# A new plan of ScalarE's order by three pairs of table sets, with the second x load and the seventh tile's last sums moved later

**Profile.** The page is one execution under the profiler, slowest core; times in us unless marked ns, Lnnn a source line. Parts: engine busy times, 40 slices in busy tenths (PEclk is TensorE's granted clock), DMA queues, the critical chain, the costliest instruction groups (busy, mean ns, idle before and its releaser), DMA issues.

```text
span 2140.8 us, 34475 instructions; the slowest of 8 cores (2136.3 to 2140.8 us)
## 1 busy us (share of the span) xinstructions
PE 2046.9 (96%) x10164; PEld 974.1 (46%) x10362; DVE 969.5 (45%) x1563; ACT 1042.3 (49%) x1419; POOL 569.2 (27%) x602
## 2 busy tenths in 40 slices
PE   6769999899999999999999999999999999999998
PEld 2334444344444444444444444444444444444446
DVE  3564465334642366234652366423663246622413
ACT  3763487326752378314872258523684138721111
POOL 3111111001042350514323162412505134021600
PEclk9889999999999999999999999999999999999999
DMA  9999999877755547555485545755565554655467
GB/s 189 206 203 192 241 205 191 221 171 178 195 156 151 155 136 208 151 156 148 138 219 145 158 137 156 204 150 156 138 184 174 155 152 136 178 145 159 134 190 227
DMA packets 210849, 368.66 MB, mean 172 GB/s; under 512 B 22896, under 2 KB 45808, under 8 KB 210672
## 3 DMA queue, kind: packets, MB, share of 16 engines
q1 hardware_dynamic: 188160, 328.05, 54.5%
q0 software_dynamic: 20880, 36.32, 12.6%
q10 hardware_dynamic: 1632, 2.10, 0.4%
HBM read 349.60 MB, written 53.08 MB: 188 GB/s over the span
## 4 chain that ended last, share of the span: by engine, by line
PE 86%; DVE 4%; issue 3%; DMA 3%; ACT 2%; POOL 1%; DVEq 0%; SPq 0%; ACTq 0%; POOLq 0%
PE psa L993 76%; PE psa L1029 3%; PE psa L1030 2%; DVE ba L1476 1%; DMA fa<-xT 1%; PE psa L1057 1%; DMA wsc<-wr 1%; PE psa L1072 1%; PE psa L1080 1%; PE psa L1082 1%; PE psa L1141 0%; PE psa L1093 0%; DMA wr<-wpk 0%; DVE fa L1419 0%; POOL fa L1590 0%
## 5 line engine op out<-in xcount | busy, mean ns | idle before, releaser
L993 PE MATMUL psa<-ba,wr 128*128 128x512 bf16 (+1 forms) x7371 | 1632.3, 375 | 28.0 <-DVE ba L1469 4.7
L993 PEld LDWEIGHTS psa<-ba,wr 128*128 128x128 bf16 x7532 | 732.4, 98 | 843.4 <-issue 40.7
L1264 ACT ACTIVATE fa<-psa 128x512 f32<-128x512 f32 x128 | 76.4, 597 | 335.5 <-PE psa L993 321.3
L1590 POOL TENSOR_TENSOR fa<-fa 128x512 f32<-128x512 f32 x136 | 155.3, 1142 | 291.7 <-DVE fa L1447 155.7
L1487 DVE TENSOR_TENSOR ba<-psa,fa 128x512 bf16<-128x512 f32 x176 | 120.5, 689 | 226.3 <-PE psa L993 178.0
L1441 DVE SCALAR_TENSOR_TENSOR fa<-fa,psa 128x512 f32<-128x512 f32 x128 | 88.0, 687 | 275.7 <-PE psa L993 259.0
L1269 ACT ACTIVATE fa<-psa 128x512 f32<-128x512 f32 x176 | 104.9, 597 | 159.2 <-PE psa L993 155.6
L1329 POOL TENSOR_TENSOR ba<-fa 128x512 bf16<-128x512 f32 x48 | 62.7, 1307 | 341.5 <-ACT fa L1220 248.0
L1364 POOL TENSOR_TENSOR fa<-fa 128x512 bf16<-128x512 f32 x48 | 62.7, 1306 | 322.1 <-DVE fa L1441 322.1
L1419 DVE SCALAR_TENSOR_TENSOR fa<-fa,psa 128x128 f32<-128x128 f32 x256 | 88.6, 346 | 101.3 <-PE psa L1072 81.4
L1385 DVE TENSOR_TENSOR_SCAN fa<-ba,fa 128x512 f32<-128x512 bf16 (+1 forms) x64 | 83.4, 1303 | 87.5 <-ACT fa L1214 87.5
(11 more groups left out here) (132 smaller groups left out, 1894.9 us busy)
## 6 DMA issues: line engine op xcount, KB each, us to landing
wr<-wsc SPq DMA_DIRECT2D x906, 256.0 KB, 2.8
wr<-wpk POOLq DMA_DIRECT2D x68, 256.0 KB, 12.1
wsc<-wr SPq DMA_DIRECT2D x68, 256.0 KB, 10.1
fa<-wpk POOLq DMA_DIRECT2D x60, 256.0 KB, 10.8
wsc<-fa SPq DMA_DIRECT2D x60, 256.0 KB, 10.6
fa<-xT SPq DMA_DIRECT2D x7, 2048.0 KB, 14.3
outT<-fa SPq DMA_DIRECT2D x7, 2048.0 KB, 12.0
wr<-wsc SPq DMA_DIRECT2D x64, 192.0 KB, 2.4
```

The costliest lines, as they stand in the source:

```text
L993: last = e.matmul(out[:, 0:b - a], lhsT=w.ap(k * 128, (k + 1) * 128), rhs=s.ap(a, b), start=start and k == 0, stop=stop and k == len(src) - 1)
L1264: e.activation(out=gate[i % 2].ap(0, n), in_=ps[BANK[stage, t, i]][:, 0:n], func=AF.Tanh, scale=0.5).then_inc(done, 1)
L1590: e.tensor_tensor(out=(SQB if p else SQA).ap(0, n), in0=x[kc].ap(0, n), in1=x[kc].ap(0, n), op=ALU.mult).then_inc(ps_ok[k], 1)
```

**Timings so far.**

- median of 3 runs: 2145.97 us (2144.44 to 2306.67)
- profiled execution, its time: 2142.66 us
- its span, slowest core: 2140.8 us (cores 2136.3 to 2140.8)
- PE (TensorE matmul) busy: 2046.9 us, 96%
- ACT (ScalarE) busy: 1042.3 us, 49%
- DVE (VectorE) busy: 969.5 us, 45%
- POOL (GpSimd) busy: 569.2 us, 27%
- granted TensorE clock, mean of the cores: 0.989 to 0.991

**Task.**

```python
u = rmsnorm(h, norm_mix_g)
q_pre, f_pre, i_pre, og_pre, xp, ga, gb = split(u @ w_in)
# branch A: recurrence over chunks, 8 heads; f = lb + (1-lb)*sigmoid(f_pre)
q, lg, k, v = silu(q_pre), log(f), 1 - f, i_pre
b = cumsum(lg)                       # per chunk; the state decays by exp(b)
o = (q*exp(b)) @ state + masked((q*exp(b)) (k*exp(-b))^T) @ v
ya = (rmsnorm_per_head(o) * sigmoid(og_pre)) @ w_br_hgrn
# branch B: trailing means over 2, 4, 8, 16 tokens
yb = pool_mixer(xp) @ w_br_pool
h = h + (sigmoid(ga)*ya + sigmoid(gb)*yb) @ w_out
u2 = rmsnorm(h, norm_ffn_g)
h = h + (silu(u2 @ w_ffn_gate) * (u2 @ w_ffn_up)) @ w_ffn_down
out = rmsnorm(h, final_norm_g)
```

**Change tried.** The model of ScalarE's tables knew two states, "t" and "e". Now it knows the functions tanh, exp, silu and ln, and three resident pairs: (tanh, exp), (silu, tanh) and (ln, exp); a function costs a switch only where it is not in the resident pair. The `hold`, which keeps ScalarE from switching between a head's `ln` and its `eb`, is 6.0 us in tile 0 in place of 2.5 us, and stays 2.5 us after it. The load of the third x tile (index 2) is issued 12 us after the 22nd up projection of tile 0 in place of the 16th. The sums of squares of tile 6's final norm wait in the model for the `u2` of tile 7. The step GP (the pooling branch's grouped projection) is not placed while a group of three down-projection steps is open.

```diff
-X1_AFTER, X2_AFTER = ("O", 0, 5), ("FU", 0, 15)
+X1_AFTER, X2_AFTER = ("O", 0, 5), ("FU", 0, 21)
...
+TABLES = {"tanh": ("tanh", "exp"), "exp": ("tanh", "exp"), "silu": ("silu", "tanh"), "ln": ("ln", "exp")}
...
-        return "a", 0.55, 2.0, "t", [("F", t, i)] + free
+        return "a", 0.55, 2.0, "tanh", [("F", t, i)] + free
     if kind == "qs":
-        return "a", 0.55, 3.0, "t", [("Q", t, i), ("th", t, i)]
+        return "a", 0.55, 3.0, "silu", [("Q", t, i), ("th", t, i)]
     if kind == "thg":
-        return "a", 0.55, 3.5, "t", [("OG", t, i)] + back("osb", t, i, 3)
+        return "a", 0.55, 3.5, "tanh", [("OG", t, i)] + back("osb", t, i, 3)
     if kind == "ln":
-        return "a", 0.77, 1.0, "e", [("th", t, i)]
+        return "a", 0.77, 1.0, "ln", [("th", t, i)]
     if kind == "en":
-        return "a", 0.67, 0.0, "e", [("scan", t, i)]
+        return "a", 0.67, 0.0, "exp", [("scan", t, i)]
...
-        self.table, self.hold = "t", False
+        self.table, self.hold = ("ln", "exp"), 0.0
...
-                    if table and table != self.table and eng == "a":
-                        if due - 1.5 + (2.5 if self.hold else 0.0) > now:
+                    if table and table not in self.table and eng == "a":
+                        if due - 1.5 + self.hold > now:
                             continue
                         cost = 1.3
...
             if eng == "a" and table:
-                self.table = table
-                self.hold = key[0] == "ln" or (self.hold and key[0] != "eb")
+                if table not in self.table:
+                    self.table = TABLES[table]
+                self.hold = (2.5 if key[1] else 6.0) if key[0] == "ln" else 0.0 if key[0] == "eb" else self.hold
...
+    def down_open(self, t):
+
+        return any(("D", t, 3 * j) in self.start and ("D", t, 3 * j + 2) not in self.start for j in range(8))
...
-                self.expect("s" + kind, t, k, self.summed if k == 0 else self.last_norm if k in (6, 13) else ())
+                late = [("u2", LAST, 7)] if (kind, t) == ("N3", LAST - 1) else []
+                self.expect("s" + kind, t, k, self.summed + late if k == 0 else self.last_norm if k in (6, 13) else ())
...
+            while kind == "GP" and work and p.down_open(m - 1):
+                fill(1)
             p.put(kind, m, i)
```

More of the change, by code:

```diff
@@ L164, in planned @@
             [("OP", t - 1, 7)] if t else all_of("pl", 0, 4) + all_of("hl", 0, 4) if i == 1 else []
-        return "a", 0.55, 2.0, "t", [("F", t, i)] + free
+        return "a", 0.55, 2.0, "tanh", [("F", t, i)] + free
     if kind == "qs":
-        return "a", 0.55, 3.0, "t", [("Q", t, i), ("th", t, i)]
+        return "a", 0.55, 3.0, "silu", [("Q", t, i), ("th", t, i)]
     if kind == "thg":
-        return "a", 0.55, 3.5, "t", [("OG", t, i)] + back("osb", t, i, 3)
+        return "a", 0.55, 3.5, "tanh", [("OG", t, i)] + back("osb", t, i, 3)
     if kind == "ln":
-        return "a", 0.77, 1.0, "e", [("th", t, i)]
+        return "a", 0.77, 1.0, "ln", [("th", t, i)]
     if kind == "en":
-        return "a", 0.67, 0.0, "e", [("scan", t, i)]
+        return "a", 0.67, 0.0, "exp", [("scan", t, i)]
     if kind == "eb":
-        return "a", 0.58, 0.0, "e", [("en", t, i)]
+        return "a", 0.58, 0.0, "exp", [("en", t, i)]
     if kind == "sq":
@@ L178, in planned @@
     if kind == "rl":
-        return "a", 0.55, 2.0, "e", [("PN", t, i)] + back("go", t, i, 2)
+        return "a", 0.55, 2.0, "ln", [("PN", t, i)] + back("go", t, i, 2)
     if kind == "rs":
-        return "a", 0.58, 2.0, "e", [("rl", t, i)]
+        return "a", 0.58, 2.0, "exp", [("rl", t, i)]
     if kind == "vc":
@@ L190, in planned @@
         free = first if i < 2 else [("mx", t, i - 2)]
-        return "a", 0.55, 2.5, "t", ([("GB", t, i)] if kind == "tb" else [("GA", t, i), ("tb", t, i)]) + free
+        return "a", 0.55, 2.5, "tanh", ([("GB", t, i)] if kind == "tb" else [("GA", t, i), ("tb", t, i)]) + free
     if kind == "sl":
-        return "a", 0.55, 2.5, "t", [("FG", t, i)] + back("ac", t, i, 2, NFC)
+        return "a", 0.55, 2.5, "silu", [("FG", t, i)] + back("ac", t, i, 2, NFC)
     if kind in ("lN1", "lN2", "lN3"):
@@ L196, in planned @@
         prev = {"N1": "u", "N2": "u2", "N3": "fin"}[kind[1:]]
-        return "a", 0.55, 1.0, "e", [(kind[1:], t, g * i + k) for k in range(g)] + (all_of(prev, t - 1) if t and i == 0 else [])
+        return "a", 0.55, 1.0, "ln", [(kind[1:], t, g * i + k) for k in range(g)] + (all_of(prev, t - 1) if t and i == 0 else [])
     if kind in ("rN1", "rN2", "rN3"):
-        return "a", 0.58, 1.0, "e", [("l" + kind[1:], t, i)]
+        return "a", 0.58, 1.0, "exp", [("l" + kind[1:], t, i)]
     if kind in ("qN1", "qN2", "qN3"):
```

**Predicted.** TensorE was taken to set the pace from the second tile on, so the change could act only in tile 0's heads. The sum was 2146 - 5 - 2 + 1 = 2140 us, between 2128 and 2149.

**After the run.** The edit hardly moved the run time (-0.25%).

The changed kernel took 2139.26 us and the kernel before 2146.34 us (medians of 8 runs each on one chip). The ratio is 0.9975, with a 95% interval from 0.9965 to 0.9986: faster by a quarter of a per cent. Disturbed executions are left out of the ratio.

What follows compares the result with a forecast made beforehand.

Steps and rivals of the forecast that it cites:

- Tile 0's heads, 5 us forecast: In tile 0's heads, where ScalarE's steps lie in chains PE waits for, the longer hold gains 5 us in the end.
- five table loads that would vanish ahead of `en`: In tile 0's heads, the longer hold removes most of five loads ahead of the exponential, 5 x 1.28 = 6.4 us.
- a later silu: In tile 0's heads, silu and the gate's tanh come later by up to some microseconds, and silu also feeds KA.
- TensorE's longest wait, 10.0 us: In tile 0's heads, PE waits 10.0 us for the mask times KA's result and the state, ends of the heads' chains.
- The wait for the masked scores: In tile 0's heads, PE waits 4.9 us for the masked scores, also an end of the heads' chains.
- the 2 us given to a better clock and a shorter wait: A slightly higher clock and a shorter wait in the second tile give 2 us more.
- The microsecond or two that the new order would cost: The new order may cost a microsecond or two in places; the sum adds 1 us.
- the later x load would move work that has slack, and cost nothing: The later x load and later sums move work that has slack; they were given nothing in the sum.
- Nothing after tile 1, as forecast: From the second tile on TensorE sets the pace; fewer table loads alone give nothing, better ScalarE order about 2 us per 240.

**Why the prediction was right, and where its sum was not.**

The time came out at 2139.26 us where 2140 was forecast, faster by 0.25% and well within 2%. The main cause is the one named, the plan of ScalarE's work in tile 0's heads with its longer hold: that stage shortened from 120.0 to 115.8 us, by 4.2 us. With the old table model and the old hold put back it took 120.1 us again, and the whole kernel was no faster than before (ratio 1.0016, from 0.9991 to 1.0042). With the old table model but the long hold it took 115.9 us, and the whole kernel was 0.20% faster (ratio 0.9980, from 0.9970 to 0.9990).

- **Tile 0's heads, 5 us forecast, 4.2 us measured.** The forecast counted five table loads that would vanish ahead of `en` (the exponential), 5 x 1.28 = 6.4 us, less something for a later silu. All five did vanish, but three more appeared ahead of `ln` (the logarithm) and two fewer ahead of the head norm's logarithm: 17 loads in the stage, before 21. ScalarE's busy time there fell by 4.9 us (79.8 to 74.9), and its idle time stayed (40.3 and 40.9): it stands idle for 5.7 us waiting for VectorE's scan, since the hold keeps it from doing other work, and less elsewhere. So the forecast's 5 us came about, by a net four loads and not by five less a delay. The order changed with them: silu no longer cuts in between a head's logarithm and its exponentials, and VectorE's product of silu and exponential ended 8.7 to 10.3 us after the start of the head's tanh in heads 3 to 7, before 10.8 to 11.9 us (medians of the cores). No run separates the order from the number of loads.
- **Which of TensorE's waits shortened.** The forecast read TensorE's longest wait, 10.0 us, as one for the mask times KA's result and the state. That line (L1408) scales the states by their decay, and the wait for it hardly moved (10.0 to 9.5 us). The wait for the masked scores did shorten, from 6.6 to 2.0 us in the median of the cores, and so did one that the forecast doesn't name, KA's for the product of silu and exponential, from 3.5 us to none. Two others grew by 2.0 and 1.6 us. So the path through ScalarE was right, and the wait that should give most was not the one that gave.
- **Hold or pairs.** The sum gave tile 0's gain to the hold alone. With the hold at 6 us and the old two-state model that stage took 115.9 us, so the hold is enough for it. With the pairs and the short hold it took 117.8 us, so the pairs alone give about half of it by another way, and the two don't add. In that last kernel the product of silu and exponential came no sooner after tanh than before (10.9 to 14.2 us in heads 3 to 7), and what shortened is TensorE's wait for the masked scores (6.6 to 2.0 us); why VectorE gets to them sooner stays open.
- **Tile 1, part of the 2 us given to a better clock and a shorter wait.** Its heads with tile 0's feed-forward took 145.6 us, before 147.4; PE's wait for silu's evictions there fell from 4.9 to 2.9 us. That comes from the pairs: with the old model and the long hold the wait was 4.9 us again and the stage took 147.3 us on the cores with a granted clock of 1.000, 149.0 in the median. Not all of the 1.8 us is won: PE's idle time in the stage fell by 1.1 us (5.6 to 4.5), and five matmuls moved into the stage after it (736 in place of 741). The higher clock did not come: the slowest cores show 0.87 and 0.90 before and 0.91 and 0.93 after in two windows of tile 0's heads, but over that stage the medians of the eight cores are 0.90 both times, and PE's shorter waits (31.2 to 26.4 us) cover the whole gain.
- **The microsecond or two that the new order would cost.** It was there, 1.2 us before the first head. With the pairs the model puts the first norm's exponential right after its logarithm, without a switch, so the first of the eight steps that scale the input starts earlier; but VectorE's steps on constants, which wait for a tanh and its table on ScalarE, now follow that first step instead of standing ahead of all eight. VectorE before, and then after:

```profile
20.11 5.38 DVE L1469 SCALAR_TENSOR_TENSOR ba<-fa 128x512 bf16<-128x512 f32 x8
```

```profile
18.97 0.75 DVE L1480 SCALAR_TENSOR_TENSOR ba<-fa 128x512 bf16<-128x512 f32 x1
...
22.13 0.25 DVE L1544 TENSOR_SCALAR fa<-fa 128x8 f32<-128x8 f32 x1 [1.69 <-ACT fa L1318]
...
22.35 4.72 DVE L1480 SCALAR_TENSOR_TENSOR ba<-fa 128x512 bf16<-128x512 f32 x7
```

  The first step starts 1.1 us earlier and the other seven end 1.6 us later in these two cores.
- **The step that failed: the later x load would move work that has slack, and cost nothing.** In this kernel it has none. PE waits 3.1 to 5.4 us for weights between 366 and 452 us, with the x load put back 2.1 to 3.2 us, and the stage at the end of tile 1 took 81.0 us, with the load put back 78.4. The later load sends 2 MB just when the weights of the pooling branch's projection are due, and the loads of 128 KB took 14.6 us to land, with the earlier load 4.3. Longer waits make 1.4 of the 2.6 us; the rest goes with a granted clock of 0.979 on six of eight cores, with the earlier load on one. That the total came out right all the same is in part luck: the forecast left this cost out, and it also left out that the stage was helped by about as much. It took 80.2 us before, 78.4 with the rest of the change, 81.0 with all of it. What helped it is not shown; the new rule for GP, which acts just there, was never taken back alone. With this move and that of tile 6's sums taken back, the kernel was 0.34% faster than before (ratio 0.9966, from 0.9952 to 0.9980).
- **Nothing after tile 1, as forecast.** From tile 1's last gate to tile 7's last residual sum the kernel takes 1674.0 us, before 1673.8, although table loads went there too (those ahead of the feed-forward's silu, over all tiles, from 68 to 49). PE is busy for 239.07 of 240 us between 820 and 1060 us, and the loads stood in ScalarE's slack.

On the price of a switch: the Trainium skill (ScalarE: Activation LUTs, What ACT_TABLE_LOAD costs) gives about 2.66 us, a load of 1283 ns and a drain of 1380 ns. The load agrees; the drain does not show here. A square ends at 99.02 us, the load runs from 99.03, and the logarithm starts at 100.33: 1.31 us from one to the next, so the measured price decides. The Trainium skill (ScalarE: Activation LUTs, Table sets: the hidden batching unit) says that one set has exp with tanh and another exp with ln, which is two of the three pairs of the change; this case's loads agree, as in tile 0's heads of the changed kernel no load stands between a head's `ln` and its `en` and `eb`, and in the kernel before tanh follows `eb` without one.

**What to carry to other kernels.**

A scheduler's model of ScalarE's table sets pays where ScalarE lies in a chain that TensorE waits for, and only there: of 45 us less ScalarE work, the 4.9 us in tile 0's heads went with 4.2 us off that stage, and after tile 1 fewer loads moved nothing. Before such a change, ask which of TensorE's waits will shorten, since the longest need not be the one that does. Holding a table through a dependent pair, even at the price of an idle engine, can be right when what cuts in is needed later than the pair. A transfer of megabytes moved by 20 us need not be free in a stretch where small weight loads land just in time: look at the time to landing of the loads beside it, and time each move of a combined change by itself, stage by stage.

**What was not expected of the hardware.**

While a transfer of 2048 KB was on its way for 21.6 us, loads of 128 KB issued in the same stretch took 14.6 us to land as a median, against 4.3 us in the same stretch of the kernel that sends it 20 us earlier. And a table load of 1.28 us stands between two activations with no more than 0.02 us on either side in the rows of the two heads shown. Activations that need nothing of each other, with no load between them, overlap there by 0.09 to 0.14 us (the tanh of 97.91 us ends at 98.53, the square starts at 98.39), so by an estimate from these rows a switch delays what follows by about 1.4 us.
